# Two pairs of output-projection chunks trade their buffers, and the third weight split waits for a later chunk

## The diff under test

Output chunks 5 and 6 go to raw slots 4 and 12, and chunks 11 and 12 to slots 14 and 15, the places of split slot 5. The loads keep their order by buffer: the same slots are filled in the same order, with the other chunk. `SPLIT_AFTER` and the split slots of the FFN chunks are turned with it: FFN chunk 0 is now split into slot 4 once output chunk 8 is used, chunk 1 into slot 3 once 10 is used, chunk 2 into slot 5 once 12 is used.

```diff
-RAW_O = (20, 13, 5, 6, 10, 14, 15, 16, 17, 18, 19, 4, 12, 3, 7, 8)
+RAW_O = (20, 13, 5, 6, 10, 4, 12, 16, 17, 18, 19, 14, 15, 3, 7, 8)
 RAW_FF = (11, 6, 10, 21, 9, 22, 4, 20, 13, 5, 12, 3, 7, 8)
 
-SPLIT_AFTER = (6, 8, 10)
+SPLIT_AFTER = (8, 10, 12)
...
 def split_slot(i):
-    return (i + 2) % 3 if i < N_IN else (5, 4, 3)[(i - N_FFN0) % 3]
+    return (i + 2) % 3 if i < N_IN else (4, 3, 5)[(i - N_FFN0) % 3]
...
-            for i in (N_IN + 4, N_IN + 12, N_IN - 5, N_IN + 1, N_IN - 4, N_IN - 3, N_IN - 2, N_IN + 2, N_IN + 3, N_IN - 1, N_IN + 14, N_IN + 15,
-                      N_IN + 5, N_IN + 6, N_IN + 11, N_IN + 13, *range(N_IN + 7, N_IN + 11), *range(N_FFN0, N_CHUNKS)):
+            for i in (N_IN + 4, N_IN + 6, N_IN - 5, N_IN + 1, N_IN - 4, N_IN - 3, N_IN - 2, N_IN + 2, N_IN + 3, N_IN - 1, N_IN + 14, N_IN + 15,
+                      N_IN + 11, N_IN + 12, N_IN + 5, N_IN + 13, *range(N_IN + 7, N_IN + 11), *range(N_FFN0, N_CHUNKS)):
                 load(sp, i)
```

## The program it belongs to

```python
def layer(x, ...):
    h = rmsnorm(x, norm1_g)
    proj = jnp.einsum('btd,de->bte', h, w_in)            # 2048 -> 5136 columns
    ...                                                  # attention, pooling mixer, gated linear attention
    mix = jnp.concatenate([out_a, out_b, out_c], axis=-1)
    x = x + jnp.einsum('btm,md->btd', mix, w_o)          # 2048 x 2048: 16 chunks of 128 rows
    h2 = rmsnorm(x, norm2_g)
    f = jax.nn.silu(jnp.einsum('btd,df->btf', h2, w_ffn_gate)) * jnp.einsum('btd,df->btf', h2, w_ffn_up)
    x = x + jnp.einsum('btf,fd->btd', f, w_ffn_down)     # D_FF = 5632: 132 chunks in the three
    ...
```

## Where the time went without the edit

| what | value |
|---|---|
| time, median of 3 | 831.15 us (830.05 to 831.4) |
| profiled execution, its own time | 827.41 us |
| its span | 825.3 us (cores 817.5 to 825.3) |
| TensorE (PE) busy | 795.0 us, 96% |
| VectorE (DVE) busy | 485.8 us, 59% |
| ScalarE (ACT) busy | 422.7 us, 51% |
| DMA | 215.15 MB, mean 261 GB/s |
| chain that ended last | PE 68%, DMA 25%, ACT 3%, DVE 3% |

### Profiler output for the unedited kernel

One profiled execution on the slowest core, in us unless ns is written; L12 is line 12 of the kernel. 1 busy time (PEld: TensorE's weight loads), 2 busy tenths in 40 slices (PEclk: granted clock), 3 DMA queues, 4 the chain that ended last, 5 costly groups with the idle time before them and its releaser, 6 DMA issues.

```text
span 825.3 us, 10225 instructions; the slowest of 8 cores (817.5 to 825.3 us)
## 1 busy us (share of the span) xinstructions
PE 795.0 (96%) x4400; PEld 558.9 (68%) x4400; DVE 485.8 (59%) x388; ACT 422.7 (51%) x367; POOL 31.2 (4%) x49
## 2 busy tenths in 40 slices
PE   5999999999999999999999999999999998999995
PEld 4999989888789778885335666666666654555553
DVE  4773443524333415332157888888888877777786
ACT  5832233314234316341218767767767665656565
POOL 0020000011000111101000000000000000000001
PEclk9999999999999999999999999999999999999998
DMA  8865567465533456979999999999999999999993
GB/s 255 290 195 154 154 176 216 123 207 143 166 107 93 166 176 195 295 243 338 305 293 336 338 341 339 328 332 340 341 330 336 337 336 338 337 336 333 336 329 95
DMA packets 34766, 215.15 MB, mean 261 GB/s; under 512 B 4962, under 2 KB 5012, under 8 KB 15634
## 3 DMA queue, kind: packets, MB, share of 16 engines
q1 hardware_dynamic: 32210, 204.26, 76.4%
q0 software_dynamic: 2224, 9.70, 3.9%
q10 hardware_dynamic: 288, 0.55, 0.3%
HBM read 212.73 MB, written 1.78 MB: 260 GB/s over the span
## 4 chain that ended last, share of the span: by engine, by line
PE 68%; DMA 25%; ACT 3%; DVE 3%; issue 0%; SPq 0%; DVEq 0%; ACTq 0%
PE psum L615 17%; PE psum L617 16%; PE psum L616 16%; DMA w_raw_high_place<-in_w_up 8%; PE psum L689 5%; DMA w_raw_extra<-in_w_up 4%; DMA gla_late<-in_w_gate 4%; DMA tab<-in_w_down 4%; DMA w_raw<-in_w 4%; PE psum L623 3%; PE psum L651 2%; PE psum L630 2%; ACT w_hi L583 1%; PE psum L860 1%; ACT w_hi_more L583 1%; DMA w_raw<-in_w_kc 1%
## 5 line engine op out<-in xcount | busy, mean ns | idle before, releaser
L588 DVE TENSOR_TENSOR w_lo_in<-w_raw,w_hi_in 128x1536 fp32r<-128x1536 f32 (+3 forms) x56 | 92.5, 1661 | 145.7 <-ACT w_hi_in L583 145.6
L615 PE MATMUL psum<-w_hi_in,inputs_split 128*128 128x384 f32 (+4 forms) x432 | 149.4, 346 | 0.0
L583 ACT ACTIVATE w_hi_in<-w_raw 128x1536 fp32r<-128x1536 f32 (+3 forms) x56 | 78.0, 1404 | 132.3 <-PE psum L617 65.6
L616 PE MATMUL psum<-w_hi_in,inputs_split 128*128 128x384 f32 (+4 forms) x432 | 144.4, 334 | 0.0
L617 PE MATMUL psum<-w_lo_in,inputs_split 128*128 128x384 f32 (+4 forms) x432 | 144.4, 335 | 0.0
L615 PE MATMUL psum<-w_hi,h_high_part 128*72 128x512 f32 x220 | 87.6, 398 | 5.5 <-DVE w_lo L588 5.1
L615 PEld LDWEIGHTS psum<-w_hi_in,inputs_split 128*128 128x128 f32 (+2 forms) x432 | 76.3, 177 | 21.0 <-issue 18.3
L617 PE MATMUL psum<-w_lo,h_high_part 128*72 128x512 f32 x220 | 86.6, 394 | 0.0
L616 PE MATMUL psum<-w_hi,h_low_part 128*72 128x512 f32 x220 | 86.4, 393 | 0.0
L616 PEld LDWEIGHTS psum<-w_hi_in,inputs_split 128*128 128x128 f32 (+2 forms) x432 | 76.5, 177 | 3.0 <-issue 0.2
L617 PEld LDWEIGHTS psum<-w_lo_in,inputs_split 128*128 128x128 f32 (+2 forms) x432 | 76.3, 177 | 2.9
(11 more groups left out here) (294 smaller groups left out, 1184.4 us busy)
## 6 DMA issues: line engine op xcount, KB each, us to landing
w_raw<-in_w SPq DMA_DIRECT2D x46, 768.0 KB, 6.9
general<-in_w_gate SPq DMA_DIRECT2D x15, 1024.0 KB, 22.7
general<-in_w_up SPq DMA_DIRECT2D x12, 1024.0 KB, 26.9
general<-in_w_down SPq DMA_DIRECT2D x11, 1024.0 KB, 32.9
w_raw_low_place<-in_w_down SPq DMA_DIRECT2D x9, 1024.0 KB, 33.7
w_raw_high_place<-in_w_up SPq DMA_DIRECT2D x7, 1024.0 KB, 33.9
w_raw_high_place<-in_w_down SPq DMA_DIRECT2D x7, 1024.0 KB, 26.0
w_raw<-in_w_gate SPq DMA_DIRECT2D x6, 1024.0 KB, 29.1
```

The source lines that it names most:

```text
L583: act.activation(w_hi[split_slot(i)][:, x], raw[raw_slot(i)][:, x], ACT.Copy).then_inc(whi_done, 1)
L588: dve.tensor_tensor(w_lo[split_slot(i)][:, x], raw[raw_slot(i)][:, x], w_hi[split_slot(i)][:, x].bitcast(F32), ALU.subtract).then_inc(wlo_ ...
L615: pe.matmul(out, a_hi_, b_hi_, start=first, stop=False, skip_group_check=True)
L616: pe.matmul(out, a_lo_, b_hi_, start=False, stop=False, skip_group_check=True)
```

## Measured

Change in run time: +1.5%.

| | before | after |
|---|---|---|
| median of 6 | 831.27 us (820.69 to 916.11) | 837.63 us (836.93 to 839.85) |
| ratio | | 1.0153 (95%: 1.0079 to 1.0227) |
| profiled execution, its own time | 827.41 us | 836.93 us |
| its span | 825.3 us | 834.8 us |

The changed kernel is slower. The size needs one more fact: in some executions of either kernel one or more pairs of neighbouring cores run at a mean granted clock of about 0.96 and take some 12 us longer than the others. All six executions after had such a pair; the profiled execution before had none, and by its time neither had the one at 820.69 us. Two executions before, 908.36 and 916.11 us, were slower still and are not in the ratio.

A forecast was written before the change was run, and what follows sets the result against it. The prediction took the DMA to bound the kernel late in the FFN: 4.9 us idle less 1.6 won gives 3.3 us, plus up to 1 us for a shallower queue; 831.15 + 3.85 = 835.0 us, range 832.3 to 839.5.

The forecast's parts named there:

- the DMA's idle time: Around the output projection: bytes stay the same, so the DMA's idle time counts at the end; net 3.3 us more.
- What is won: FFN chunk 9's load leaves about 10 us earlier and fills the DMA hole at 417 to 420; 1.6 us in all.
- The hole in front of chunk 12's load: FFN chunk 12's load waits for the third split; the DMA idles from about 426.7 to 431.5, some 4.9 us.
- 3.3 us net: Around the output projection: 4.9 us of DMA idle time less the 1.6 us won.
- TensorE's loss of 7 to 8 us: After the third split: VectorE's adds start at 430.3, TensorE's transposes at about 434.6 and not 426.80.
- TensorE's loss alone would be absorbed: At the kernel's end: TensorE is not the bound there, so its loss of 7 to 8 us alone costs nothing.
- at most 1 us for the buffers it frees later: Late FFN loads: the later release of chunk 17's buffer leaves a shallower queue, up to 1 us more.

The follow-up runs named there:

- the gap alone: Kernel before with 11 memsets of VectorE ahead of its residual adds, so TensorE idles while slots, loads and splits stay; 827.96 us, ratio 1.0069.

## Afterwards

### Why the time went up, and where the prediction was off

What was forecast was 835.0 us, 3.85 us more than 831.15, by way of the DMA's idle time. The median measured was 837.63 us, inside the range given, and the direction was right; the ratio of 1.0153 (1.0079 to 1.0227) is far above the 1.0046 that was forecast.

**The main cause is the third weight split.** It now waits for output chunk 12 in place of chunk 10 and ends at 428.9 us, 9.7 us behind the second. Two things queue behind it: VectorE's residual adds, for which TensorE stands 7.07 us, and the load of FFN chunk 12 with all later loads. With the adds moved ahead of that split the cost on one chip fell from 0.62% (0.41 to 0.83; 5.1 us) to 0.30% (0.16 to 0.43; 2.5 us), and with the loads of chunks 12 and 13 swapped as well, on another chip, executions with all cores at full clock took 819.2 us against 820.0 us for the kernel before. No other cost of the change was seen.

Point by point:

- That loads bound the kernel late in the FFN, so that what counts is the DMA's idle time: right on cores at full clock, to one or two microseconds. In the 110 us from the first FFN load's issue core 0 moved 324 GB/s before, and 307 with the change; at 340 GB/s that is 5.5 us, and 5.1 us were measured on a chip where all cores ran at full clock.
- What is won, chunk 9's load 10 us earlier: on core 3 it left at 406.4 in place of 416.9, and filled the hole at 417 to 420, where the rate was 341 GB/s after and 175 before. Right.
- The hole in front of chunk 12's load, forecast as 4.9 us from 426.7 to 431.5: right. On the second chip the DMA was busy 0.03 of 426 to 429 and 0.36 of 429 to 432, which is (0.97 + 0.64) x 3 = 4.8 us of idle time. With the gain taken off, 3.3 us net were forecast for the loads alone; with the adds ahead of the split, which leaves this hole and takes TensorE's loss away, 2.5 us (1.3 to 3.5) were measured.
- TensorE's loss of 7 to 8 us: right, 7.07 us.
- **The step that failed: that TensorE's loss alone would be absorbed, with at most 1 us for the buffers it frees later.** It costs more than twice that. With the adds behind the split the change costs 5.1 us, with them ahead of it 2.5 us: TensorE's 7.07 us brought 2.6 us on top. Alone they cost more: with VectorE's adds held back by 11 memsets in the kernel before, so that TensorE stood for 7.37 us, and the loads' order and buffers untouched, the time rose by 0.69% (0.47 to 0.92), 5.7 us. There the DMA was idle not at 426 but at 444 to 450 (busy 0.56 of the time), as FFN chunks 15 to 17 go into buffers that TensorE frees. With the change this second hole is at 447 to 450, 161 GB/s, and comes on top of the first. The two do not add up in full (0.30% for the first hole, 0.69% for the late TensorE alone, 0.62% for both); that loads which left late for the first reason wait less for the second would explain it, but no run shows it.
- **Not in the sum at all: the granted clock.** A core in a pair at a mean clock of 0.96 was bound by TensorE to the end (95% of its chain), and there its lateness seems to count in full. In executions with such a pair the changed kernel with its gap filled by 7.03 us of unused matmuls took 837.8 us and the kernel before 831.1 us; with the adds ahead of the split and the two loads swapped, so that TensorE is not late, it took 831.7 us. All six executions of the first comparison after the change had such a pair, and one of before, by its time of 820.69 us, did not, which is how a ratio of 1.0153 comes of a change that costs 0.6% to 0.8%. For the first three executions before, 830.05 to 831.4 us, only the time is known; they lie where such executions of that kernel lay on another chip (830.5 to 831.5 us), so a pair is likely, but that is argued.
- The fall of the clock to 0.50 in the gap is not what the cost comes of. With the gap filled by 8 unused matmuls (7.03 us) no such fall was seen on the cores at full clock, and the kernel still took 5.8 us more than the kernel before (two executions, on another chip than the 5.1 us of the change itself). A smaller part is not excluded: without the fall FFN chunk 17's load left 2.1 us earlier, counted from chunk 0's, so up to about 2 us of TensorE's lateness may be the clock's.

What stays open is what brings the pairs to 0.81. It was not seen in the 4 executions of the changed kernel nor in 6 with the gap alone on one chip, and it was seen in executions of the kernel before, on two chips: on one of them in 9 of 17, against 4 of 6 with the change and its gap filled. Whether the change makes a pair more likely, as all six executions of the first comparison would suggest, is open too.

### What to carry to other kernels

When a buffer that feeds an in-order queue comes free later, list everything that stands behind it: here one split held a load queue and, through VectorE's order of instructions, TensorE too. An engine that has slack at the end is not free to be late in the middle: here it freed the buffers of a queue that had run shallow, and its lateness turned into idle time of the queue, of which most was missing at the end. When two kernels are compared on eight cores, read each core's granted clock first, and compare executions of like clocks.

### What the hardware showed that was not expected

In TensorE's gap of 7.07 us the granted clock fell to 0.50 of full, 1.2 GHz, on core 3 (0.95 at 425 to 428, 0.50 at 428 to 431), and it was still 0.50 at 434 to 437, when TensorE had worked again since 432.55. The Trainium skill, TensorE: Matmul & The Clock Gate, Part 1, says that the throttled state is the default and activity releases it; the trace agrees, with 0.50 in the gap and 1.00 again at 438 to 441.

On some pairs of neighbouring cores the clock was 0.81 for about 160 us (442 to 601 on core 3 of the changed kernel, about 384 to 545 on core 0 with the gap filled, but for 0.50 to 0.60 at 388 to 392), with TensorE fully busy on both sides. The same page, Part 1, tells of a peak-current limiter at 13/16 of the clock, 81.2%, that takes the whole die and holds while the load lasts. The level agrees with the 0.81 here. The rest does not: with the gap filled one pair had it while the other two cores of its die stayed at 0.996 and 0.998, and it ended under the same load. The measurement decides.

A lone matmul of 128x64 by 128x512 in float32 took 0.86 us (30 in 25.91 us), where in the kernel before a pair with outputs in the two halves of the partitions takes the same 0.86 us together (the starts of the rows of the output projection's matmuls, two each, lie 0.86 us apart).
